# The first eight weight pieces of a mixture of experts: four split on ScalarE and GpSimd inside the routing block, four more loaded there

## The diff under test

`AHEAD` is 4. Inside the routing block ScalarE, after its last exponential, makes `expert_high` of pieces 0 to 3, GpSimd makes their `expert_rest`, and SyncE issues the loads of pieces 7 to 10, each of which waits for the `expert_rest` of the piece whose raw slot it takes. The block `experts` no longer does these.

```diff
+AHEAD = SPLIT_SLOTS - 1
...
-    def rest(self, dve, n):
-        dve.wait_ge(self.high_done, n + 1)
+    def rest(self, engine, n):
+        engine.wait_ge(self.high_done, n + 1)
         s = n % SPLIT_SLOTS
-        self.nc.vector.tensor_tensor(self.rest_part[:, s, :], self.raw[:, n % RAW_SLOTS, :],
-                                     self.high_part[:, s, :].bitcast(F32), ALU.subtract).then_inc(self.rest_done, 1)
+        engine.tensor_tensor(self.rest_part[:, s, :], self.raw[:, n % RAW_SLOTS, :],
+                             self.high_part[:, s, :].bitcast(F32), ALU.subtract).then_inc(self.rest_done, 1)
...
+        @block.sync
+        def _(sp):
+            for n in range(RAW_SLOTS, RAW_SLOTS + AHEAD):
+                weights.load(sp, n)
+
+        @block.gpsimd
+        def _(pool):
+            for n in range(AHEAD):
+                weights.rest(pool, n)
...
             nc.scalar.activation(ratio[:], diff[:], ACT.Exp).then_inc(ratio_done, 1)
+            for n in range(AHEAD):
+                weights.high(act, n)
...
         @block.sync
         def _(sp):
-            for n in range(RAW_SLOTS, len(UNITS)):
+            for n in range(RAW_SLOTS + AHEAD, len(UNITS)):
                 weights.load(sp, n)
...
             x_in(0)
-            for n in range(SPLIT_SLOTS - 1):
-                weights.high(act, n)
...
             x_in(0)
-            for n in range(SPLIT_SLOTS - 1):
-                weights.rest(dve, n)
```

## The computation

```python
def hierarchical_moe(h, w_group, b_group, w_router, b_router, w_gate, w_up, w_down):
    tok = h.reshape(T, D)                       # T = 1024 tokens, D = 1024
    g_logits = tok @ w_group + b_group          # 4 groups
    g_sel = argmax(g_logits)
    e_logits = ...                              # 8 experts of the chosen group
    top_l, top_i = lax.top_k(e_logits, TOP_K)   # 2 of them
    ...
    def expert_block(args):                     # all in f32, 32 experts
        e, rows_tok, rows_w = args
        xb = tok[rows_tok]
        a = xb @ w_gate[e]                      # 1024 x 512
        u = xb @ w_up[e]                        # 1024 x 512
        y = (jax.nn.silu(a) * u) @ w_down[e]    # 512 x 1024
        return y * rows_w[:, None]
    ...
    out = zeros.at[row_tok].add(ys)
```

## The kernel as it stood

| | |
|---|---|
| time, median of 3 runs | 2916.69 us (2915.69 to 2917.02) |
| profiled execution: its own time, and its span | 2916.03 us, 2914.4 us |
| busy: PE, PEld, DVE, ACT, POOL | 2594.1, 1930.6, 1429.5, 993.2, 289.8 us |
| L1255 ACT expert_high, 128x2048, x192 | mean 1916 ns |
| L1261 DVE expert_rest, 128x2048, x192 | mean 2288 ns |
| one weight piece; one store of an expert's output rows | 1024 KB; 352 KB |
| median time from issue to landing of a weight piece | 16.5 to 17.2 us |

### Its profile

One profiled execution on the slowest core, in us unless ns is written; L12 is line 12 of the kernel. 1 busy time (PEld: TensorE's weight loads), 2 busy tenths in 40 slices (PEclk: granted clock), 3 DMA queues, 4 the chain that ended last, 5 costly groups with the idle time before them and its releaser, 6 DMA issues. The chain is left out here.

```text
span 2914.4 us, 27768 instructions
## 1 busy us (share of the span) xinstructions
PE 2594.1 (89%) x11216; PEld 1930.6 (66%) x11216; DVE 1429.5 (49%) x1332; ACT 993.2 (34%) x1099; POOL 289.8 (10%) x184
## 2 busy tenths in 40 slices
PE   6799975966999999954999989998979999998998
PEld 2388642864666666634777766665758888886877
DVE  5534286147988888856213641112344434433343
ACT  2311102025777777644113541111232222222232
POOL 3310311000111121223200000000020000000000
PEclk9799986967999999986999989999979999999999
DMA  3051113046999999954111011111221111114222
GB/s 128 22 165 43 46 43 117 1 171 229 375 377 372 375 376 371 373 224 178 44 37 37 1 45 50 43 36 43 80 94 51 49 45 50 50 36 152 95 86 109
DMA packets 180748, 380.05 MB, mean 130 GB/s; under 512 B 11886, under 2 KB 115438, under 8 KB 164264
## 3 DMA queue, kind: packets, MB, share of 16 engines
q1 hardware_dynamic: 167576, 338.91, 32.9%
q0 software_dynamic: 13072, 39.76, 4.2%
HBM read 342.02 MB, written 39.74 MB: 131 GB/s over the span
## 5 line engine op out<-in xcount | busy, mean ns | idle before, releaser
L1261 DVE TENSOR_TENSOR expert_rest<-expert_raw,expert_high 128x2048 fp32r<-128x2048 f32 x192 | 435.8, 2288 | 78.4 <-ACT expert_high L1255 77.0
L1255 ACT ACTIVATE expert_high<-expert_raw 128x2048 fp32r<-128x2048 f32 x192 | 367.4, 1916 | 128.9 <-DMA expert_raw<-in_w_up_dram 66.6
L139 PE MATMUL up_ps<-hT_high,w_up_high 128*128 128x512 f32 x704 | 274.9, 391 | 7.3 <-PEq L518 7.3
L140 PE MATMUL up_ps<-hT_rest,w_up_high 128*128 128x512 f32 x704 | 274.8, 390 | 0.0
L141 PE MATMUL up_ps<-hT_high,w_up_rest 128*128 128x512 f32 x704 | 274.6, 390 | 0.0
L179 DVE TENSOR_TENSOR w_up_rest<-res,w_up_high 128x1024 fp32r<-128x1024 f32 x44 | 57.0, 1298 | 246.8 <-ACT w_up_high L175 246.8
L139 PE MATMUL down_ps<-w_down_high,prod_high 128*128 128x512 f32 x352 | 139.1, 395 | 19.4 <-DVE w_down_rest L179 12.4
L139 PEld LDWEIGHTS up_ps<-hT_high,w_up_high 128*128 128x128 f32 x704 | 132.7, 188 | 35.3 <-issue 7.7
L141 PEld LDWEIGHTS up_ps<-hT_high,w_up_rest 128*128 128x128 f32 x704 | 132.7, 188 | 27.8
L140 PEld LDWEIGHTS up_ps<-hT_rest,w_up_high 128*128 128x128 f32 x704 | 132.7, 189 | 27.6
L175 ACT ACTIVATE w_up_high<-res 128x1024 fp32r<-128x1024 f32 x44 | 46.5, 1060 | 296.3 <-PE up_ps L141 296.3
(11 more groups left out here) (357 smaller groups left out, 5299.1 us busy)
## 6 DMA issues: line engine op xcount, KB each, us to landing
expert_raw<-in_w_gate_dram SPq DMA_DIRECT2D x64, 1024.0 KB, 16.7
expert_raw<-in_w_up_dram SPq DMA_DIRECT2D x64, 1024.0 KB, 17.2
expert_raw<-in_w_down_dram SPq DMA_DIRECT2D x64, 1024.0 KB, 16.5
res<-in_w_in_dram SPq DMA_DIRECT2D x48, 512.0 KB, 4.1
res<-in_w_up_dram SPq DMA_DIRECT2D x44, 512.0 KB, 4.0
w_down_raw<-in_w_down_dram SPq DMA_DIRECT2D x44, 512.0 KB, 3.2
expert_rows<-y_rows POOLq DMA_DIRECT2D x32, 352.0 KB, 7.4
res<-in_x_dram SPq DMA_DIRECT2D x16, 512.0 KB, 9.1
```

The costliest lines, as they stand in the source:

```text
L139: nc.tensor.matmul(out, w_high, x_high, start=start, stop=False)
L140: nc.tensor.matmul(out, w_high, x_rest, start=False, stop=False)
L1255: self.nc.scalar.activation(self.high_part[:, n % SPLIT_SLOTS, :], self.raw[:, n % RAW_SLOTS, :], ACT.Copy) \
L1261: self.nc.vector.tensor_tensor(self.rest_part[:, s, :], self.raw[:, n % RAW_SLOTS, :], self.high_part[:, s, :].bitcast(F32), ALU.subtract) ...
```

## Forecast, written ahead of the run

The prediction took the expert stage as bound by weight loads, with DMA engines full at 376 GB/s. Early loads save 12.4 us, less 3 for a thin start and 3 for slower routing: 6.4 us, giving 2910.3 us (range 2904.5 to 2915.5).

## On the chip

The kernel now needs 0.51% more time.

The changed kernel takes 2932.3 us (median; 2928.74 to 2935.98) against 2916.86 us before, a ratio of 1.0051 with a 95% interval of 1.0036 to 1.0066: about 15 us slower. The profiled execution took 2935.12 us, its span 2933.4 us.

The account below looks back on a forecast made before the run.

Parts of the forecast that it names:

- The slowdown of the routing: Routing, VectorE's chain to `row_ids`: GpSimd working beside it was estimated to cost 3 us in all.
- The other side: Routing: subtractions halve VectorE's speed and are slowed; `row_ids` 12 us later, about 2919 us; slower by over 0.2%: chance 0.09.
- 12.4 us for four loads taken out of a full stream: Expert stage: four loads moved into the routing's idle DMA time save 4 x 3.1 = 12.4 us.
- that thin start: Expert stage start: load 12 waits for TensorE to use piece 0 and a split; estimated cost 3 us.
- GpSimd's own time: Routing: each 128x2048 subtraction on GpSimd should take 5.4 us, four ending near 671.5, just ahead of `row_ids`.
- The wait for the first rest: Expert stage start: TensorE's 5.06 us wait falls away, but was not added because loads bind the stage.
- the prediction's sum: Whole kernel: 12.4 - 3 - 3 = 6.4 us saved, giving 2910.3 us.

## Looking back

### Why the prediction was wrong

The main cause of the outcome is one: while GpSimd subtracts, reading SBUF, VectorE's operations with two SBUF inputs stand still. The four subtractions of 4.48 us lay across a chain of eight tiny additions (0.19 us each before); four of these lasted 4.42 to 4.51 us, and the list of rows came 17.0 us later. With GpSimd filling the same tiles instead of subtracting, everything else as changed, that stretch took 31.61 us, as before (31.60), and the kernel's time couldn't be told from the time before (ratio 0.9991, 0.9978 to 1.0005).

- **The slowdown of the routing, which I put at 3 us and which was 17.0: the step that failed first.** I took it as a factor on VectorE's time, from another stage where a 1.2 us subtraction took up to 3.35 us beside GpSimd, and argued that short operations lose little. The hold doesn't depend on how short the operation is: it lasts to the end of GpSimd's instruction. With the subtractions cut into four, an addition took 1.2 us instead of 4.4. The Trainium skill says this on its page "SBUF — State Buffer", section "SBUF: two separate sides": the port pair that GpSimd and VectorE share is an exclusive lock for a whole instruction, and a VectorE instruction with two SBUF inputs needs it only against a GpSimd instruction that reads SBUF. The traces agree: 4.4 us beside a subtraction of 4.5 us, 1.2 beside one of 1.26, and 0.19 beside a fill. The 3.35 us of the other stage fits such a hold, which I read as a rate: that subtraction began at 1359.77 us, GpSimd's ran from 1359.25 to 1362.05, and it ended 1.07 us behind GpSimd's, at 1363.12.
- **The other side.** As the strongest way to be slower I named GpSimd's subtractions slowing this chain, with 12 us for it and about 2919 us, and gave slower by over 0.2% a chance of 0.09. The place was right. The mechanism wasn't: I had VectorE at half speed and GpSimd slowed as well, but VectorE was stopped and GpSimd lost nothing (4.48 us for each of the four). The size was 17.0 us, and that case still let the early loads pay for most of it.
- **12.4 us for four loads taken out of a full stream: the second step that failed; no gain could be measured.** With the four loads put back behind the routing the time stayed (ratio 1.0047 against 1.0051, and the intervals leave at most about 5 us), and TensorE began its pieces at the same distances from the list of rows. I had read the full DMA engines of the later stage, from 900 us, as the bound of the whole stage. Up to piece 66 or so TensorE sets the pace, 2.92 us a piece, and a load can't go out until TensorE has used the piece 12 places earlier; only behind that do the loads bind, at the 3.1 us a piece that I had. The four early loads left the engines emptier behind them (share 0.62 and 0.86 instead of 0.89 and 0.99). 47 us behind the list of rows the changed kernel had moved 14.9 MB, one piece more than before (13.9), and so had the kernel with the loads put back. I priced that thin start at 3 us; it took all of the 12.4.
- **GpSimd's own time** did no harm to the sum: 4.48 us a piece where I had 5.4.
- **The wait for the first rest, 5.06 us, which I left out of the sum**, was the one gain that the traces show. TensorE started 3.3 us nearer to the list of rows after the change, and with fills in place of the subtractions the stretch from the first routing operation to the end of the experts was 3.2 us shorter. It fits TensorE setting the pace where it begins, but the measured times don't show it (ratio 0.9991 with the fills, an interval that holds 1).

With 17.0 us for the routing, nothing for the loads and so nothing for their thin start, the prediction's sum gives 2933.7 us, 1.4 us from the 2932.3 measured; it leaves out the earlier start. In the two traces the changed stretches, from the first routing operation (`logits`) to the last `y_rows` copy, the end of the expert stage, take 656.8 us against 640.0, 16.8 us longer, beside a median that rose by 15.4 us. In the changed kernel's one trace the 3.3 us of the earlier start are lost again, most of them between pieces 66 and 165; it wasn't lost so with the loads put back (the last copy 604.6 us behind `row_ids`) or with the fills (605.2 us). The granted clock of TensorE over the later stage was 0.97 in that trace and 0.99 in the three others; whether that took it, and what lowered it, stays open.

### What to carry to other kernels

An idle GpSimd is not free beside a busy VectorE: before giving it an elementwise operation that reads SBUF, look which VectorE instructions run at that time, and count one whole GpSimd instruction for each dependent VectorE operation with two SBUF inputs, up to all the time that GpSimd works there (17.9 us here, of which 17.0 were lost). The profile counts the hold as VectorE's busy time. A prefetch is worth its transfer time only where loads bind from that point on: follow the ring of slots back to what frees them, piece by piece, and see whether the next loads come any earlier. A full DMA share doesn't by itself say that TensorE waits for loads: here TensorE was busy for 180.7 of 181 us beside full DMA engines.

### What the runs showed of the hardware

- Beside GpSimd's 128x512 subtractions VectorE's operations with one input ran undisturbed (reciprocal 0.20 us, reduction 0.52 us, copy from PSUM 0.46 us), but a `TENSOR_SCALAR` of 128x8 took 1.28 us instead of 0.16.
- GpSimd's zero fill of 128x2048 took 1.80 us, its subtraction 4.48 us; beside the fills only that `TENSOR_SCALAR` was longer (0.51 us), and the chain to `row_ids` wasn't.
- GpSimd was slower beside VectorE too: where VectorE made four rests (2.28 us each) at the start of the expert block, GpSimd's first three indirect DMAs took 2.46, 1.79 and 1.88 us instead of 1.10, 0.99 and 0.98, and the first turn of rows came 7.6 us behind `row_ids` instead of 6.3. Whether this is the same hold isn't shown.
